# One pass over the up and down weights for the first two groups of positions, and an order in which every kind of piece has its own place and step

## The chip, the cores and the metric

The kernel runs on all 8 cores of one Trainium2 chip. Each core computes its own positions with the same program. The metric is device time in microseconds (us) of the slowest core. Before the change three runs gave a median of 961.13 us (959.80 to 963.23).

## The reference, cut to what matters

One layer of a decoder over 16,384 prompt positions and 1,024 sample positions, model width 1,024, hidden width 4,096:

```python
h   = rmsnorm(x, g_in)
q, k, v, u = split(h @ w_in)
attn = sink_attention(rope(q), rope(k), v)        # 8 heads of 64, window of 128
pool = pool_mix(u) @ pool_w                       # trailing means over 2/4/8/16
mix  = concat(rmsnorm(attn), rmsnorm(pool)) @ w_out
x   += rmsnorm(mix)
x   += rmsnorm(relu(rmsnorm(x) @ w_up) ** 2 @ w_down)
x   += sigmoid(x @ w_ple_gate + b) * (p @ w_ple)
```

The weights come as f32 and are used as bf16.

## The kernel before

**Groups.** A core has 17 tiles of 128 positions and a halo, in six groups. Group 0 has 256 columns (one prompt tile and the sample tile), groups 1 to 5 have 384. All activations are transposed: channels on the 128 partitions, positions along the free axis, so a projection is a run of matmuls `128x128` by `128xN` with N = 256 or 384.

**Pieces.** The work of a group is cut into pieces, named by kind, group and index. The first part of a group is the norm of x (`xs`, `xm`, `h`), the projections `q`, `k`, `v`, `u`, the pooling (`pool`, `pmm`), the attention (`qk`, `ex`, `pv`), the norms of the two halves of the mix (`cmP`, `cmA`, `ct`), the output projection `out` with its squares `oe`, and the residual with the next norm (`m2`, `m3`, `m4`, `m5`, `m6`). The second part is the MLP: 32 pieces `up` with `re` (relu and square), 32 pieces `down` with `fe` (copy and square), the norm (`dm`, `fr`, `x3`) and the gate (`gate`, `tn`). The sums of squares go to 128-row sums over TensorE (`stat_mm`, L525: `xm`, `cmP`, `cmA`, `m2`, `m5`, `dm`), and the adds for them run on POOL (L515).

**Order.** `order()` gives every piece a number and sorts. Each engine walks this one list and issues its own instructions of each piece, in order; waits between engines are semaphores. So whatever stands behind a waiting instruction on an engine waits too. In the kernel before, the numbers come from two tables with a shape for a whole first part, which is shifted from group to group, and a period for the second parts. The MLP of group g runs among the first part of group g+2.

**Weights.** `out`, `up`, `down` and `gate` come in blocks of 1,024 KB of bf16. Each is read as f32 and cast by a transfer of POOL's queue (L1210) into one of three ring slots, or early into `ring_x` or `ring_ff`, two buffers that serve other uses later. SP writes it back to memory (`scr_up` and the like), and each later group fetches it from there through SP's queue. The last two `down` blocks and the two `gate` blocks are cast from memory to memory (`cm`, L1230). `up` has 8 blocks of 4 pieces; `down` has 8 blocks, each one output tile over the whole hidden width. A slot is refilled after the last matmul on its block and, for a cast block, after the write-back.

**Buffers.** `xbuf` holds x of three groups, `h1T` the squared hidden activations of one group (32 tiles), `ff` the output of the MLP.

Of the kernel before, what the change touches and what calls it, by code (L numbers as in the profile page):

```python
# [6 lines left out]
F32 = mybir.dt.float32  # L7
BF16 = mybir.dt.bfloat16
# [28 lines left out]
CT = [4, 5, 6, 7, 0, 1, 2, 3]  # L37

# [15 lines left out]
def first_part(a, t, f, P, ahead):  # L54

    n, nt = len(steps(a)), len(RT[a])
    o = [(P["tab"] if a else TIME["tab0"], ("tab", a, 0)), (P["xm"], ("xm", a, 0)), (P["xm"] + 1, ("xr", a, 0)),
         (P["m2"], ("m2", a, 0)), (P["m2"] + 1, ("mr", a, 0)), (P["m5"], ("m5", a, 0)), (P["m5"] + 1, ("hr", a, 0)),
         (P["v"], ("v", a, 0)), (P["ve"], ("ve", a, 0)), (P["cmP"], ("cmP", a, 0)), (P["cmP"] + 1, ("cpr", a, 0)),
         (P["cmA"], ("cmA", a, 0)), (P["cmA"] + 1, ("car", a, 0))]  # L60
    for j, (kind, i) in enumerate((("q", 0), ("q", 1), ("k", 0))):
        o += [(P["q"] + P["q_step"] * j, (kind, a, i)), (P["qr"] + P["q_step"] * j, (kind + "r", a, i))]
    for c in range(8):
        o += [(P["xs"] + P["xs_step"] * c, ("xs", a, c)), (P["h"] + 0.65 * c, ("h", a, c)),
              (P["out"] + P["out_step"] * c, ("out", a, c)), (P["oe"] + P["out_step"] * c, ("oe", a, c)),
              (P["m3"] + P["m3_step"] * c, ("m3", a, c)), (P["m4"] + P["m3_step"] * c, ("m4", a, c)),
              (P["m6"] + 0.65 * c, ("m6", a, c))]
    for c in range(4):
        o += [(P["u"] + P["u_step"] * c, ("u", a, c)), (P["ue"] + P["u_step"] * c, ("ue", a, c)),
              (P["pool"] + P["pool_step"] * c, ("pool", a, c)), (P["pmm"] + P["pmm_step"] * c, ("pmm", a, c)),  # L70
              (P["pe"] + P["pmm_step"] * c, ("pe", a, c)), (P["ctP"] + 0.6 * c, ("ct", a, 4 + c)),
              (P["ctA"] + 0.6 * c, ("ct", a, c))]
    for j in range(2 * n):
        q = P["qk"] + P["qk_step"] * j
        o += [(q, ("qk", a, j)), (q + P["ex"], ("ex", a, j)), (q + P["mk"], ("mk", a, j))]
    for i in range(nt):
        for kind in ("pv", "pd", "pl", "pn", "ps", "pa"):
            o.append((P[kind] + P["pv_step"] * i, (kind, a, i)))
    return [(t + f * u - (ahead if p[0] in ("xs", "xm", "xr", "h") else 0), p) for u, p in o]


def second_part(g, up, ustep, dn, dstep, x3, gt, gstep):

    o = [(x3 - 2.5, ("dm", g, 0)), (x3 - 1.5, ("fr", g, 0))]
    for m in range(32):
        o += [(up + ustep * m, ("up", g, m)), (up + ustep * m + 1.7, ("re", g, m)), (dn + dstep * m / 4, ("down", g, m))]
    for c in range(8):
        o += [(dn + dstep * (c + 1) + 0.4, ("fe", g, c)), (x3 + 1.1 * c, ("x3", g, c)), (x3 + 1.8 + 1.1 * c, ("xb", g, c)),
              (gt + gstep * c, ("gate", g, c)), (gt + gstep * c + 1.7, ("tn", g, c))]
    return o  # L90


PACE = {
# [59 lines left out]
def build_nc():  # L153
# [49 lines left out]
    def cast_src(k, b):  # L203
        return full[k][b].rearrange("p (c n) -> p c n", c=2)
# [45 lines left out]

    o_pt = top[0]
# [76 lines left out]
    def rot_of(g, n):  # L328
# [10 lines left out]
    blocks = [(k, g, b // 4) for k, g, b in ORDER  # L339
              if k in ("out", "up", "down", "gate") and b % 4 == 0]  # L340
# [30 lines left out]
    s_acc = signal("acc", ring_sq)  # L371
# [49 lines left out]
    s_dn = signal("dn", pieces("fe"))  # L421
    s_ffc = signal("ffc", pieces("fe"))
# [40 lines left out]
    def mlp_free(ev):  # L463

        n = mlp.index(ev) - 3
        if n < 0:
            return s_init, 1
        k, g, i = mlp[n]
        if k == "up":
            return s_relu, s_relu.at[g, i]  # L470
        if k == "down":
            return s_sq, s_sq.at["fe", g, i]
        if k == "gate":
            return s_tanh, s_tanh.at[g, i]
        return s_mul, s_mul.at[g, i]
# [15 lines left out]
    def block_done(e, j):  # L491
        k, g, b = blocks[j]
        if k == "down":
            e.wait_ge(s_dn.sem, s_dn.at[g, b])
# [3 lines left out]
        if is_cast(blocks[j]):  # L498
            e.wait_ge(d_cv[k, b].sem, 16)
# [1005 lines left out]
```

## Time and profile before

| | |
|---|---|
| median of 3 runs | 961.13 us (959.80 to 963.23) |
| profiled execution, slowest core (4) | span 954.2 us; other cores 943.6 to 954.2 |
| TensorE busy | 810.5 us (85%) |
| VectorE / ScalarE / GpSimd busy | 495.0 / 404.0 / 410.6 us |
| mean granted TensorE clock, core 4 | 0.943 |
| bytes moved by transfers | 176.79 MB |

The span runs from the first to the last instruction. The profiled execution has no time of its own beside it; the median of the runs is 6.9 us longer than the span. PE is TensorE, DVE VectorE, ACT ScalarE, POOL GpSimd, SP SyncE. A granted clock of 1.00 is TensorE's higher level (2.4 GHz), 0.50 its lower one (1.2 GHz).

### The profile page before, as it was taken

The page shows a single profiled execution, that of the slowest core. Times are in us where ns is not written, and L with a number is a line of the kernel's source. Part 1 is how long each engine was busy: PE and PEld are TensorE (multiplying, and loading weights), DVE is VectorE, ACT ScalarE, POOL GpSimd, SP SyncE. Part 2 cuts the span into 40 slices and gives each one's busy share as a digit, 9 for nine tenths or more (in the row PEclk, how much of TensorE's full clock was granted, in tenths as well). Part 3 has the DMA queues.
Part 4 walks back from the last instruction along what each step waited for, and adds up shares of the span by engine and source line. Part 5 has one row for each costly group of instructions (what it writes and reads, how often), then busy time and mean ns, then how long its engine had stood idle before and what let it go on. Part 6 is the DMA issues. An engine that isn't in the chain of part 4 may idle for free.

```text
span 954.2 us, 17287 instructions; the slowest of 8 cores (943.6 to 954.2 us)
## 1 busy us (share of the span) xinstructions
PE 810.5 (85%) x5134; PEld 469.7 (49%) x5134; DVE 495.0 (52%) x883; ACT 404.0 (42%) x846; POOL 410.6 (43%) x464
## 2 busy tenths in 40 slices
PE   0746777968777899989999989999989999999965
PEld 0424434643554656445656445656445666656533
DVE  2767974788144454463756463756463540250062
ACT  3244454436235440645640645640645531341132
POOL 3145643465266320637630637630637421220165
PEclk9957869997998999999999999999999999999988
DMA  8999968998984672336742336752434766666852
GB/s 216 173 208 165 136 176 245 178 222 223 249 247 141 243 240 97 131 132 245 247 175 97 129 136 244 246 173 96 140 134 179 245 204 197 205 199 207 195 199 101
DMA packets 28185, 176.79 MB, mean 185 GB/s; under 512 B 4512, under 2 KB 5792, under 8 KB 9760
## 3 DMA queue, kind: packets, MB, share of 16 engines
q1 hardware_dynamic: 20368, 138.84, 43.4%
q0 software_dynamic: 7296, 35.98, 21.1%
q10 hardware_dynamic: 432, 0.86, 0.4%
q8 instruction: 46, 0.75, 0.3%
q14 instruction: 43, 0.35, 0.1%
HBM read 176.00 MB, written 32.90 MB: 219 GB/s over the span
## 4 chain that ended last, share of the span: by engine, by line
PE 55%; DVE 13%; DMA 11%; issue 9%; POOL 7%; ACT 4%; DVEq 0%; ACTq 0%; POOLq 0%; SPq 0%
PE ps L734 22%; PE ps L719 17%; PE ps L552 4%; DMA xbuf<-xin 3%; DMA ring<-scr_up 3%; PE ps L745 2%; DMA ring<-w_down 2%; PE ps L525 2%; PE ps L560 2%; POOL accX L515 2%; DMA ring<-scr_gate 2%; POOL accP L515 2%; PE ps L699 1%; DVE mixb L1158 1%; DMA ring<-w_up 1%
## 5 line engine op out<-in xcount | busy, mean ns | idle before, releaser
L734 PE MATMUL ps<-h1T,ring 128*128 128x384 bf16 (+1 forms) x1536 | 248.7, 318 | 8.1 <-DMA ring<-w_down 6.0
L719 PE MATMUL ps<-rot,ring 128*128 128x384 bf16 (+1 forms) x1440 | 235.7, 322 | 12.5 <-DMA ring<-scr_up 4.6
L734 PEld LDWEIGHTS ps<-h1T,ring 128*128 128x128 bf16 x1536 | 148.7, 98 | 100.6 <-issue 16.9
L719 PEld LDWEIGHTS ps<-rot,ring 128*128 128x128 bf16 x1440 | 140.1, 98 | 106.2 <-issue 23.6
L1178 DVE TENSOR_TENSOR h1T<-hr 128x384 bf16<-128x384 bf16 (+1 forms) x192 | 103.3, 546 | 134.9 <-ACT hr L913 134.4
L515 POOL TENSOR_TENSOR accB<-accB,sq 128x384 f32<-128x384 f32 (+1 forms) x42 | 43.0, 1023 | 275.9 <-ACT sq L773 275.3
L913 ACT ACTIVATE hr<-ps 128x384 bf16<-128x384 f32 (+1 forms) x192 | 88.3, 468 | 100.5 <-PE ps L719 92.9
L515 POOL TENSOR_TENSOR accP<-accP,sq 128x384 f32<-128x384 f32 (+1 forms) x102 | 104.2, 1022 | 32.5 <-ACT sq L773 28.2
L699 PE MATMUL ps<-catT,ring 128*128 128x384 bf16 (+1 forms) x352 | 63.7, 328 | 16.1 <-DVE catT L1152 8.9
L745 PE MATMUL ps<-rot,ring 128*128 128x384 bf16 (+1 forms) x384 | 68.7, 321 | 4.1 <-DMA ring<-scr_gate 2.4
L1266 POOL TENSOR_TENSOR xbuf<-xbuf,mixb 128x384 f32<-128x384 f32 (+1 forms) x48 | 49.2, 1029 | 43.9 <-DVE mixb L1158 43.9
L1158 DVE SCALAR_TENSOR_TENSOR mixb<-mixb,gcol,RX 128x384 f32<-128x384 f32 (+1 forms) x48 | 42.6, 906 | 36.8 <-ACT RX L765 36.8
L552 PE MATMUL ps<-rot,wi 128*128 128x384 bf16 (+1 forms) x288 | 54.5, 342 | 7.9 <-DVE rot L1041 5.3
L773 ACT ACTIVATE sq<-xbuf 128x384 f32<-128x384 f32 (+1 forms) x84 | 41.7, 509 | 41.7 <-POOL xbuf L1266 24.6
L1189 DVE SCALAR_TENSOR_TENSOR th<-th,ps 128x384 f32<-128x384 f32 (+1 forms) x48 | 25.4, 530 | 63.6 <-ACT th L945 63.6
L699 PEld LDWEIGHTS ps<-catT,ring 128*128 128x128 bf16 x352 | 34.5, 101 | 43.3 <-issue 26.7
L1270 POOL TENSOR_TENSOR ff<-ff,xbuf 128x384 f32<-128x384 f32 (+1 forms) x40 | 42.7, 1083 | 30.0 <-DVE ff L1183 30.0
L773 ACT ACTIVATE sq<-ps 128x384 f32<-128x384 f32 (+1 forms) x102 | 48.4, 475 | 13.6 <-PE ps L677 11.4
L745 PEld LDWEIGHTS ps<-rot,ring 128*128 128x128 bf16 x384 | 37.5, 99 | 31.0 <-issue 10.6
L515 POOL TENSOR_TENSOR accX<-accX,sq 128x384 f32<-128x384 f32 x35 | 35.6, 1017 | 35.5 <-ACT sq L773 30.3
L1276 POOL TENSOR_TENSOR ff<-ff,th 128x384 f32<-128x384 f32 (+1 forms) x40 | 38.3, 960 | 28.2 <-DVE th L1189 27.9
L823 ACT ACTIVATE ubuf<-ps 128x384 f32<-128x384 f32 (+1 forms) x24 | 11.3, 472 | 88.3 <-PE ps L560 83.2
(150 smaller groups left out, 1002.6 us busy)
## 6 DMA issues: line engine op xcount, KB each, us to landing
ring<-scr_dn SPq DMA_DIRECT2D x42, 1024.0 KB, 5.5
ring<-scr_up SPq DMA_DIRECT2D x40, 1024.0 KB, 6.7
ring<-scr_gate SPq DMA_DIRECT2D x12, 1024.0 KB, 5.0
ring<-scr_out SPq DMA_DIRECT2D x9, 1024.0 KB, 5.9
xbuf<-xin SPq DMA_DIRECT2D x5, 1536.0 KB, 8.5
ring<-w_down POOLq DMA_DIRECT2D x6, 1024.0 KB, 14.1
scr_dn<-ring SPq DMA_DIRECT2D x6, 1024.0 KB, 8.0
y<-ff POOLq DMA_DIRECT2D x16, 384.0 KB, 5.0
```

The costliest lines, as they stand in the source:

```text
L515: e.tensor_tensor(out=a[:, 0:n], in0=a[:, 0:n], in1=sq_of(ev)[:, 0:n], op=ALU.add).then_inc(s_acc.sem, 1)
L552: last = e.matmul(ps[:, pair + ab, 0:N - lo], lhsT=wi[:, a + ab, k, :], rhs=rot_of(g, N)[:, k, lo:N], start=(k == 0), stop=(k == 7))
L699: last = e.matmul(ps[:, 3 + i % 4, 0:M], lhsT=buf[:, (i % 4) * 1024 + k * 128:(i % 4) * 1024 + k * 128 + 128], rhs=v8(catT, M)[:, k, :], s ...
L719: last = e.matmul(ps[:, mlp_bank((kind, g, i)), 0:M], lhsT=buf[:, k * 512 + (i % 4) * 128:k * 512 + (i % 4) * 128 + 128], rhs=rot_of(g, M) ...
L734: last = e.matmul(ps[:, bank, 0:M], lhsT=buf[:, k * 128:(k + 1) * 128], rhs=h1T[:, k, 0:M], start=(k == 0), stop=(k == 31))
L745: last = e.matmul(ps[:, mlp_bank(("gate", g, i)), 0:M], lhsT=buf[:, (i % 4) * 1024 + k * 128:(i % 4) * 1024 + k * 128 + 128], rhs=rot_of(g ...
L773: e.activation(out=sq_of(ev)[:, 0:n], in_=src, func=AF.Square).then_inc(s_sq.sem, 1)
L913: e.activation(out=hr[n % 3][:, 0:M], in_=ps[:, mlp_bank(("up", g, i)), 0:M], func=AF.Relu).then_inc(s_relu.sem, 1)
L1158: e.scalar_tensor_tensor(out=v, in0=v, scalar=gcol[:, 24 + i:25 + i], in1=RX[:, 0:M], op0=ALU.mult, op1=ALU.mult).then_inc(s_mx.sem, 1)
L1178: e.tensor_tensor(out=h1T[:, i, 0:M], in0=h, in1=h, op=ALU.mult).then_inc(s_h1.sem, 1)
L1266: e.tensor_tensor(out=v, in0=v, in1=v8(mixb, M)[:, i, :], op=ALU.add).then_inc(s_x2.sem, 1)
L1270: e.tensor_tensor(out=v, in0=v, in1=x_real(g)[:, i, :], op=ALU.add).then_inc(s_x3.sem, 1)
```

## The change

Groups 0 and 1 take every `up` and `down` block from one load. The hidden width is done in two halves, because the activations of both groups have to be held: `h1a` and `h1b` have 16 tiles each. A `down` block of this pass holds two output tiles over half the hidden width. The first half's result is copied by ACT into `ff_sum` (new piece `fa`); the second half's is added to it by DVE, and ACT takes the squares from the sum. The adds for `xs` of group 0 stay on DVE and signal a semaphore of their own, x of group 2 is loaded by a piece `lx`, and POOL issues group 0's load of p behind `x3` of group 0.

```diff
+MERGED = (0, 1)
+ADD_DVE = {("xs", 0)}
...
+SPLIT = {"up": 16, "re": 16, "down": 8, "gate": 4, "tn": 4, "ct": 4}
...
+    ("out", 1, 0): (879.91, 0.209), ("oe", 1, 0): (813.906, 0.497),
...
+    for kind, g, n in families():
+        part = SPLIT.get(kind, n)
+        for i in range(n):
+            start, step = PLAN[kind, g, i // part]
+            o.append((start + step * (i % part), (kind, g, i)))
...
+    def first_use(k, b, of):
+
+        if k == "down":
+            h, c = b // 4, 2 * (b % 4)
+            return of[k][c:c + 2, :, 2048 * h:2048 * h + 2048].rearrange("c p n -> p c n")
...
+    def block_of(k, g, i):
+        return k, (0 if g in MERGED and k in ("up", "down") else g), i // 4
+
+    def last_of(j):
+        k, g, b = blocks[j]
+        return k, (MERGED[-1] if g in MERGED and k in ("up", "down") else g), 4 * b + 3
...
-        free = list(range(NRING))
-        if (k == "up" and g == 0) or (k == "out" and g < 2):
-            free = [0, 1] + ([] if 4 in place else [4]) + [3, 2]
+    EARLY = {("out", 0, 0): 0, ("out", 0, 1): 4, ("up", 0, 0): 3, ("up", 0, 1): 2, ("out", 1, 0): 0, ("out", 1, 1): 1}
+        free = [EARLY[k, g, b]] if (k, g, b) in EARLY else list(range(NRING))
...
+    def down_at(g, i):
+
+        if g in MERGED:
+            return i // 2, 8 * (i % 2), 16 * (i // 16), 16
+        return 8 + i // 4, 8 * (i % 4), 0, 32
...
+                elif kind == "fa":
+                    e.wait_ge(s_dn.sem, s_dn.at[g, i])
...
+                    e.activation(out=ff_sum(g, i), in_=ps[:, mlp_bank(("down", g, i)), 0:M],
+                                 func=AF.Copy).then_inc(s_ffa.sem, 1)
...
+                elif kind == "fe" and g in MERGED:
...
+                    e.tensor_tensor(out=ff_sum(g, i), in0=ps[:, mlp_bank(("down", g, 8 + i)), 0:M], in1=ff_sum(g, i),
+                                    op=ALU.add).then_inc(s_ffm.sem, 1)
...
-                if (kind, g, i) == ("up", 0, 5):
-                    block_done(e, place.index(4))
+                if kind == "lx":
+                    block_done(e, max(j for j in range(len(blocks)) if place[j] == 4))
                     load_x(2)
```

The table `PLAN` has a start and a step for each kind and group (the diff line above is one of some 250). In the order that it gives, the matmuls of TensorE stand as follows. First, the beginning of the merged pass: `rot_46` and `rot_47` are the normed activations of groups 0 and 1, `ring_111` to `ring_113` the three slots, and `rot_48` begins the first part of group 2. Of the changed kernel:

```order
61 L861 MATMUL ps<-rot_46,ring_113 128x256 x32
62 L861 MATMUL ps<-rot_46,ring_111 128x256 x32
63 L861 MATMUL ps<-rot_46,ring_112 128x256 x16
64 L667 MATMUL ps<-accP,ones_f 128x384
65 L861 MATMUL ps<-rot_46,ring_112 128x256 x16
66 L861 MATMUL ps<-rot_47,ring_ff 128x384 x32
67 L861 MATMUL ps<-rot_47,ring_113 128x384 x32
68 L861 MATMUL ps<-rot_47,ring_111 128x384 x24
```

Before, group 0's `down` was followed by group 1's `up` on blocks that were loaded again:

```order
146 L734 MATMUL ps<-h1T,ring_108 128x256 x32
147 L525 MATMUL ps<-accB,ones_f 128x256
148 L719 MATMUL ps<-rot_47,ring_106 128x384 x32
149 L719 MATMUL ps<-rot_47,ring_107 128x384 x24
150 L525 MATMUL ps<-accP,ones_f 128x384
```

So the `up` of group 1 now stands right behind a half `up` of group 0 and reads the same four buffers.

Second, the first part of group 4 on TensorE, from its last projection to `out`. Before, `down` matmuls (L734) of group 2 stand between its `qk` (L613) and `pmm` (L677):

```order
281 L734 MATMUL ps<-h1T,ring_106 128x384 x24
282 L613 MATMUL ps<-qT,kT_69 128x2x128 x4
283 L734 MATMUL ps<-h1T,ring_107 128x384 x8
284 L613 MATMUL ps<-qT,kT_69 128x2x128 x4
285 L677 MATMUL ps<-rT,pw 128x384
286 L734 MATMUL ps<-h1T,ring_107 128x384 x8
287 L613 MATMUL ps<-qT,kT_68 128x512 x4
288 L677 MATMUL ps<-rT,pw 128x384
```

After, no matmul of another group stands there; `qk` is L755, `pmm` L819, `v` L711 and the `pv` pair L780 and L803, up to `out` (L841) and the `up` of group 3 (L861), of which the last rows are shown:

```order
303 L711 MATMUL ps<-wi,rot_47 128x128 x24
304 L819 MATMUL ps<-rT,pw 128x384
305 L755 MATMUL ps<-qT,kT_73 128x2x128 x8
306 L819 MATMUL ps<-rT,pw 128x384
307 L755 MATMUL ps<-qT,kT_72 128x512 x4
...
326 L667 MATMUL ps<-accP,ones_f 128x384
327 L667 MATMUL ps<-asum,ones_f 128x384
328 L841 MATMUL ps<-catT,ring_112 128x384 x32
329 L841 MATMUL ps<-catT,ring_113 128x384 x32
330 L861 MATMUL ps<-rot_46,ring_111 128x384 x32
```

The first parts of groups 2, 3 and 5 have `up` and `down` matmuls of another group between their `qk` and `pv`; that of group 4 has none.

Third, POOL at the end of group 1's first part. The casts of `up` blocks 2 and 3 into slots 0 and 1 stand behind the last adds of `oe` of group 1 (`accP`), since these slots hold its `out` blocks:

```order
68 L657 TENSOR_TENSOR accP<-accP,sq_89 128x384
69 L657 TENSOR_TENSOR accP<-accP,sq_87 128x384
70 L657 TENSOR_TENSOR accP<-accP,sq_88 128x384
71 L1375 DMA ring_111<-w_up 128x4096
72 L1375 DMA ring_112<-w_up 128x4096
73 L1430 TENSOR_TENSOR xbuf_44<-xbuf_44,mixb 128x384 x3
```

Before, three `up` blocks were cast at the start, and the fourth was issued ahead of the adds of group 2's `xs` (`accX`):

```order
70 L1253 AFFINE_SELECT PT_58<-PT_58 128x4x128
71 L1250 AFFINE_SELECT PT_56<-PT_56 128x4x128 x2
72 L1210 DMA ring_107<-w_up 128x4096
73 L1233 DMA wp<-w_ple 128x2048
74 L1195 DMA peT<-pein 128x512
75 L515 TENSOR_TENSOR accX<-accX,sq_84 128x384
```

Two casts that were early or in the middle of the start are now issued behind `out` of group 1. SP issues 16 block fetches fewer: group 1's `up` and `down` blocks.

## Rows read from the trace of the kernel before

**Rows 1.** The page, span in 40 slices: PE, granted clock, DMA.
```profile
PE   0746777968777899989999989999989999999965
PEclk9957869997998999999999999999999999999988
DMA  8999968998984672336742336752434766666852
```

**Rows 2.** Windows of core 4, among them the period from down(1) to down(2).
```profile
core 4: us, PE busy (x) PEld busy (x) DVE busy (x) ACT busy (x) POOL busy (x), PEclk, DMA share, GB/s
0.00:300.00 300.00, 201.27 (x1402) 120.61 (x1403) 185.21 (x348) 124.15 (x278) 142.82 (x176) 0.84 0.91 199
300.00:900.00 600.00, 573.69 (x3544) 330.68 (x3542) 289.72 (x512) 263.24 (x538) 236.70 (x255) 1.00 0.55 181
352.45:495.44 142.99, 135.28 (x835) 76.21 (x833) 79.95 (x134) 69.49 (x140) 67.44 (x72) 1.00 0.49 172
```

**Rows 3.** The page, costliest groups: down and up matmuls.
```profile
L734 PE MATMUL ps<-h1T,ring 128*128 128x384 bf16 (+1 forms) x1536 | 248.7, 318 | 8.1 <-DMA ring<-w_down 6.0
L719 PE MATMUL ps<-rot,ring 128*128 128x384 bf16 (+1 forms) x1440 | 235.7, 322 | 12.5 <-DMA ring<-scr_up 4.6
```

**Rows 4.** Timeline of PE: the states from which the sum is made.
```profile
140.63 3.71 PE L719 MATMUL ps<-rot,ring_ff 128*128 128x256 bf16 x32
291.75 1.19 PE L525 MATMUL ps<-accB,ones_f 128*128 128x256 f32 x2 [7.18 <-POOL accB L515]
352.45 3.74 PE L734 MATMUL ps<-h1T,ring 128*128 128x384 bf16 x22
495.44 2.76 PE L734 MATMUL ps<-h1T,ring 128*128 128x384 bf16 x16
743.91 33.96 PE L719 MATMUL ps<-rot,ring 128*128 128x384 bf16 x208
```

**Rows 5.** Timeline of PE: the last pmm(0), q(1), and out(1).
```profile
60.96 0.37 PE L677 MATMUL ps<-rT,pw 128*128 128x256 bf16 x1 [4.44 <-DVE ubuf L1108]
90.25 1.16 PE L552 MATMUL ps<-rot,wi 128*128 128x384 bf16 x5
139.19 0.62 PE L661 MATMUL ps<-PT,vE 128*64 128x512 bf16 x4 [0.84 <-DVE catT L1128]
149.00 0.98 PE L699 MATMUL ps<-catT,ring 128*128 128x384 bf16 x5
```

**Rows 6.** Timeline, group 0 from m2 on PE to the last m6 on DVE.
```profile
96.07 1.06 PE L525 MATMUL ps<-accP,ones_f 128*128 128x256 f32 x2
115.36 1.08 PE L525 MATMUL ps<-accP,ones_f 128*128 128x256 f32 x2 [0.69 <-POOL accP L515]
125.39 4.75 DVE L1164 SCALAR_TENSOR_TENSOR rot<-xbuf,gcol,RA 128x256 bf16<-128x256 f32 x8
```

**Rows 7.** Timeline of POOL: issue of up block 3, and of ten later casts.
```profile
134.47 0.59 POOL L1210 DMA_DIRECT2D ring<-w_up  x1
162.93 0.57 POOL L1210 DMA_DIRECT2D ring<-w_up  x1
...
260.12 0.57 POOL L1210 DMA_DIRECT2D ring<-w_down  x1 [5.45 <-PE ps L699]
```

**Rows 8.** DMA issues: count, KB of each, median us to landing.
```profile
ring<-scr_up SPq DMA_DIRECT2D x40, 1024.0 KB, 6.7
ring<-w_down POOLq DMA_DIRECT2D x6, 1024.0 KB, 14.1
scr_dn<-ring SPq DMA_DIRECT2D x6, 1024.0 KB, 8.0
```

**Rows 9.** Windows of 10 us in the uncovered first part of group 1.
```profile
110.00:120.00 10.00, 5.46 (x37) 1.97 (x34) 8.74 (x13) 5.57 (x13) 7.77 (x10) 0.77 1.08 143
120.00:130.00 10.00, 5.76 (x24) 1.56 (x23) 9.48 (x14) 5.50 (x10) 7.05 (x9) 0.50 0.75 274
130.00:140.00 10.00, 8.71 (x49) 3.79 (x48) 6.07 (x14) 5.60 (x12) 4.06 (x7) 0.70 0.44 86
```

More of the change, by code:

```diff
@@ L51, in steps @@
     return out
[L54 to L79, printed above, removed]
@@ L82, in second_part @@
[L82 to L90, printed above, removed]
@@ new lines, in families @@
+def families():
+    out = []
+    for g in range(NG):
+        n, nt = 2 * len(steps(g)), len(RT[g])
+        for kind in ("tab", "xm", "xr", "v", "ve", "k", "kr", "cmP", "cpr", "cmA", "car", "m2", "mr", "m5", "hr", "dm", "fr"):
+            out.append((kind, g, 1))
+        out += [("q", g, 2), ("qr", g, 2)]
+        out += [(kind, g, 4) for kind in ("u", "ue", "pool", "pmm", "pe")]
+        out += [(kind, g, 8) for kind in ("xs", "h", "ct", "out", "oe", "m3", "m4", "m6", "fe", "x3", "xb", "gate", "tn")]
+        out += [(kind, g, n) for kind in ("qk", "ex", "mk")]
+        out += [(kind, g, nt) for kind in ("pv", "pd", "pl", "pn", "ps", "pa")]
+        out += [(kind, g, 32) for kind in ("up", "re", "down")]
+        if g in MERGED:
+            out.append(("fa", g, 8))
+    out += [(kind, 0, 1) for kind in ("esk", "pwp", "wpl", "wpp", "so", "old", "tbs", "tbc")]
+    return out + [("cm", 0, 4), ("lx", 2, 1)]
@@ L723, in _ @@
                 elif kind == "down":
[L724 to L736 removed]
+                    d, k0, kb, nk = down_at(g, i)
+                    bank = mlp_bank((kind, g, d))
+                    if k0 == 0:
+                        ring_wait(block_of("down", g, i))
+                        free, value = mlp_free((kind, g, d))
+                        e.wait_ge(free.sem, value)
+                    buf = ring[place[blocks.index(block_of("down", g, i))]]
+                    col = 128 * nk * (d % 2) if g in MERGED else 0
+                    for k in range(k0, k0 + 8):
+                        if d % 8 == 0:
+                            e.wait_ge(s_h1.sem, s_h1.at[g, kb + k])
+                        last = e.matmul(ps[:, bank, 0:M], lhsT=buf[:, col + k * 128:col + (k + 1) * 128],
+                                        rhs=h1_of(g, kb + k), start=(k == 0), stop=(k == nk - 1))
+                    if k0 + 8 == nk:
                         last.then_inc(s_dn.sem, 1)
@@ L914, in _ @@
                                  func=AF.Relu).then_inc(s_relu.sem, 1)
+                elif kind == "fa":
+                    e.wait_ge(s_dn.sem, s_dn.at[g, i])
+                    if i == 0 and g:
+                        block_done(e, max(j for j in range(len(blocks)) if place[j] == 3))
+                    if (g, i) == (0, 4):
+                        e.wait_ge(s_tabv.sem, s_tabv.last)
+                        e.wait_ge(s_tabs.sem, s_tabs.last)
+                    e.activation(out=ff_sum(g, i), in_=ps[:, mlp_bank(("down", g, i)), 0:M],
+                                 func=AF.Copy).then_inc(s_ffa.sem, 1)
+                elif kind == "fe" and g in MERGED:
+                    e.wait_ge(s_ffm.sem, s_ffm.at[g, i])
+                    square(ev, ff_sum(g, i), M)
                 elif kind == "fe":
-                    e.wait_ge(s_dn.sem, s_dn.at[g, i])
-                    bank = mlp_bank(("down", g, i))
+                    e.wait_ge(s_dn.sem, s_dn.at[g, 8 + i])
+                    bank = mlp_bank(("down", g, 8 + i))
                     if i == 0 and g == NG - 1:
@@ L920, in _ @@
                         e.wait_ge(s_dm.sem, s_dm.at[g - 1])
-                    elif i == 0 and g:
+                    elif i == 0:
                         e.wait_ge(d_y.sem, d_y.at[g - 1, 6])
                         e.wait_ge(s_dm.sem, s_dm.at[g - 1])
-                    elif i == 0:
-                        block_done(e, max(j for j in range(len(blocks)) if place[j] == 3))
                     e.activation(out=v8(ff_of(g), M)[:, i, :], in_=ps[:, bank, 0:M], func=AF.Copy).then_inc(s_ffc.sem, 1)
@@ L1220, in _ @@
                 if is_cast(blocks[j]) and before[j] >= 0:
-                    k, g, b = blocks[before[j]]
-                    casts.setdefault(seq[seq.index((k, g, 4 * b + 3)) + 2], []).append(j)
+                    casts.setdefault(seq[seq.index(last_of(before[j])) + 2], []).append(j)
             for kind, g, i in ORDER:
```

217 lines of the change are left out of this document (137 added, 80 removed), and 95 rows, old and new, of tables (PACE, PACE0, PLAN, TIME).

## The prediction

> **What bounds the kernel now.** I read the slices of the span first. TensorE stands at 9 tenths and a full clock from about a third of the span on; before that it is at 6 to 8 with a clock of 5 to 9, while the transfers are busy at 8 and 9 [rows 1]. By windows: 201.3 us of PE work in the first 300 us, at a mean clock of 0.84 and a DMA share of 0.91; 573.7 us in the next 600, at 1.00 and 0.55 [rows 2]. So there are two kernels: a loading stage of 300 us that loses 99, and a steady stage in which TensorE is the bound. The costliest groups agree: `down` 248.7 us and `up` 235.7 us of PE time, with idle times ahead of them of only 8.1 and 12.5 [rows 3]. Sixteen fetches fewer are therefore worth nothing by themselves: in the steady stage, where DMA has half its time free, a fetch is hidden, and the fetches of group 1 lie there or at its edge. What can pay is that TensorE gets work that needs no new block while the f32 weights still arrive.
>
> The prices: a matmul of 384 columns is 33.96/208 = 0.163 us, one of 256 is 3.71/32 = 0.116 [rows 4]. An MLP half of 256 matmuls is 41.8 us for groups 1 to 5, and 29.7 for group 0. `up` and `down` together: 83.6 and 59.4.
>
> **A state to compare.** I measure both kernels at the end of the MLPs of groups 0 and 1 with the first part of group 2 done. Before, group 0's end is the `dm` at 291.75, which waited 7.18 us for POOL's adds, and group 1's `up` follows it at about 292.7 [rows 4]. Its MLP alone is 83.6 us, so the equal state is 292.7 + 83.6 = 376.3. What remains after it is the same work in both kernels: two gates, the first parts of groups 3 to 5, four MLPs.
>
> **Start to the normed input of group 1's MLP.** In the order after, the state scores of group 0 no longer stand behind the `pmm` that waited 4.44 us for DVE [rows 5]; tables and stat adds moved with them, and I take 7 us off everything to `q` of group 1 (bounds 0 and 10, the idle there being that one wait and some smaller ones). So `q` of group 1 comes at 83 in place of 90.25. Group 1's first part keeps its own length, since nothing covers it in either kernel up to its `pv`; its last `pv` row of before begins at 139.19 and `out` at 149.00, with `up` of group 0 in between [rows 5]. After: last `pv` at 132, `out` near 141, with both blocks already in slots. Its 64 matmuls are 10.4 us, and waits for `ct` some 2 to 3: its end is near 154, its last `oe` add with it. From `m2` to the last `m6`, group 0 needed 96.07 to 125.39 + 4.75 = 130.1, or 34.1 us [rows 6]. The `m5` sum stood at 115.36, and DVE did pooling until 125.39, some 7 to 8 us longer than the chain asked; without that it is 26 to 27 (384 columns in place of 256 make POOL's sixteen ops longer, less other work on DVE makes it shorter). I take 178 for the whole of the normed input, between 174 and 184.
>
> **What this puts at risk.** The `up` blocks 2 and 3 are cast only behind the last `oe` add of group 1, near 152, where before three were cast at the start and the fourth was issued at 134.47 [rows 7]. A cast lands in about 14.1 us [rows 8], two at once by the observed spacing (below) in up to 22: 166 to 174. That is before 178, so it costs nothing on the path as long as the norm chain is longer than the landing; if the chain were gone, it would be 12 to 20 us of waiting.
>
> **The merged pass.** `up` of group 1, first half: 128 matmuls, 20.9 us, on four blocks that are present: 178 to 199. What is left is three quarters of both MLPs, 0.75 x (83.6 + 59.4) = 107.2 us, and the first part of group 2. For that I take the period from one `down` to the next, 143.0 us [rows 4] with a busy PE for 135.3 of them at clock 1.00 [rows 2]: less 83.6 of MLP and 13.0 of gate (80 matmuls of 0.163) there remain 46.4, its waits included. End: 199 + 107 + 46 = 352.
>
> Does the weight stream keep up? Before, ten casts were issued between 162.93 and 260.12 [rows 7], one in 10.8 us, at a DMA share near 1. After, ten casts remain from about 188, when `up` of group 1 frees its first slot, and two blocks come from memory at 6.7 us. At 10.8 us that ends at 188 + 9 x 10.8 + 14 = 299, and two fetches more 313: ahead of 352. A merged block holds TensorE for 32 x (0.163 + 0.116) = 8.9 us, and with group 2's first part 107 + 46 over 12 blocks gives 12.8 us for each. So the stream has 2 us of slack for each block. A slot's own circle is 14.1 to land and the longer of use and write-back (8.0 to 12.8), 22 to 27 us; over three slots 7.4 to 9.0. Both fit, the first not by much. The gain of this stage is 376 - 352 = 24 us, between 8 (input at 184, some 10 us of block waits) and 36 (input at 174, no waits in group 2's part).
>
> `fa` and the adds of `fe` are 32 more instructions on ACT and DVE, of the kind and size of half a microsecond, beside 154 us of matmuls; they cost nothing unless a PSUM bank waits for one, then under 5 us in all, which the bounds hold.
>
> **What is lost later.** Group 4's first part stands uncovered: after its `v`, TensorE meets no MLP matmul until group 3's `up`. The nearest rows are group 1's, uncovered in the same way. From 110 to 140 PE was busy for 5.46, 5.76 and 8.71 us, at clocks 0.77, 0.50 and 0.70 [rows 9]. At full clock that work is 5.46 x 0.77 + 5.76 x 0.50 + 8.71 x 0.70 = 13.2 us, so 30 us passed for 13.2: a loss of 16.8. From the last `pv` to `out` there are 9 us more [rows 5], of which a sum or two is work: 8. Then `out` starts at a low clock, 2. Together 27, between 15 (DVE is free of rope tables and of group 0's norms then; the DMA is calm) and 34. Before, such a first part cost 46.4 less its work of about 36, or 10. Net 17.
>
> Against that hold the other way: `out` of group 3 now stands behind `dm` of group 2, and `out` of group 5 behind `dm` of group 3; a `dm` that has nothing ahead of it waited 7.18 us for POOL [rows 4]. Two of them cost 0 to 14 against before; the first part's own sums, which stand there too, wait at the same time, so I take 2. Loads of x and p that moved are covered by more than 80 us of matmuls: 0, and 4 if the p load binds the first gate.
>
> **A rule against the change.** In 120 to 130, PE was busy for 58% and its granted clock was 0.50, the lower level, after a stretch of matmuls with waits between them at 0.77 [rows 9]. The Trainium skill ("TensorE: Matmul & The Clock Gate", section "HAM oscillation — how this bites in real kernels") says that a wait between bunches of matmuls sends the array back to its lower clock, and that each bunch then begins slow. The trace agrees in this stretch. By the rule the gap would take the clock of all its matmuls, not half of them: the last rival below, worked out from the rows.
>
> **Sum.** 954.2 - 24 + 17 + 2 = 949.2 us of span. The median of the runs shown is 6.9 above the profiled span, so about 955 us as measured, 0.6% faster.
>
> **Rivals.** One per cent hangs on two large terms of opposite sign, so each of their ends is a case.
> - *The weight stream sets the merged pass* (slower). If a block takes 14 us and more in place of 10.8, because each slot's cast waits for its write-back while that waits behind other writes, twelve blocks end the pass at 188 + 12 x 15 = 368, with the last use and group 1's sums 376: nothing is gained, and 19 us are lost: 973 of span, 980. It decides from (352 - 188)/12 = 13.7 us for a block on. For it: casts landed in 14.1 us, and the transfers stood at 8 or 9 tenths in nine of the first ten slices [rows 1]. Against it: 10.8 was reached with nearly as much other traffic, and `up` of group 1 now needs none.
> - *The gap is small* (much faster). Group 4's first part has DVE and POOL almost to itself, loses 15, and the pass ends at 342: 954.2 - 34 + 5 + 2 = 927, or 934. Against it: DVE's chain of pooling and qk is most of group 1's gap, and it is no shorter for group 4.
> - *It doesn't move* (same). The stage gains 19 and the gap takes it: 961. The saved fetches are hidden in either kernel.
> - *The clock stays low through the gap* (slower). All of the 13.2 us of matmuls at the lower level make 26.4 busy in place of 19.9, and `out` of group 4 takes 20.8 in place of 10.4: 949 + 6.5 + 8.4 (2 of it are in the sum) = 964, or 971. For it: 0.50 in one window [rows 9]. Against it: 0.77 and 0.70 beside it.
>
> **How the numbers follow.** Chances: forecast 0.50 (own range 943 to 966), much faster 0.18, same 0.10, weight stream 0.15, clock 0.07. A measurement of this kernel can tell 0.3%, so faster ends at 958.2 and slower begins at 964.0. Of the forecast's half, 0.35 lies under the first, 0.07 between, 0.08 above. Faster: 0.35 + 0.18 + 0.02 of the neutral case's edge = 0.55; slower: 0.08 + 0.15 + 0.07 + 0.01 = 0.31; same 0.14. The range reaches from the small gap to the slow stream: 928 to 980.
>
> **What would show it.** Right: the normed input of group 1 ends at 174 to 184; group 1's `up` runs 21 us without a wait; the last `down` of group 1 ends near 352 (group 0's half in front of it); in the merged pass the waits for `w_down` and `w_up` sum to less than 10 us; a window of some 30 us near group 4's `qk` with a PE share under 0.7 and a clock under 1. Wrong: that end past 362, waits for casts over 15 us, or no dent at group 4.

## The result and the profile after

| | before | changed |
|---|---|---|
| median (4 runs each, same chip) | 962.18 us (959.80 to 964.30) | 981.13 us (979.61 to 985.71) |
| ratio to before, 95% interval | | 1.0202 (1.0173 to 1.0232) |
| span of the profiled execution, slowest core | 954.2 us (core 4) | 980.2 us (core 7) |
| bytes moved | 176.79 MB | 160.01 MB |

The changed kernel is 2% slower, where 0.6% faster was forecast; its time lies just outside the range. Some executions show a lower granted clock on one die and take longer: ratios and intervals leave them out, medians count them. The two spans differ by 26.0 us and the medians by 19.0: the changed kernel's profiled execution took 981.77 us, 1.6 more than its span, while the 954.2 of the kernel before lies 8.0 under its median. The account by stages below is one of spans. The slices of the page (busy tenths, granted clock, DMA) answer to [rows 1]:

```profile
PE   0748677799998888989988857999999799989976
PEclk9957769799999989999998966999999999989988
DMA  7999975375979946846244401541545645545672
```

TensorE stands at 8 or 9 tenths from the ninth slice on, where before it did so from the fourteenth; the transfers stay high up to the fourteenth slice, before up to the twelfth. New is the dent in slices 24 and 25: PE at 5 and 7, the clock at 6, DMA at 0 and 1. The same by windows of core 7, which are the merged pass from group 1's `up` on, the MLP of group 2 with the first part of group 3 and two gates, the gap, the MLP of group 3 with the first part of group 5, and the rest:

```profile
186.00:363.40 177.40, 166.25 (x1135) 107.49 (x1136) 73.72 (x161) 68.68 (x151) 57.91 (x66) 0.97 0.73 155
363.40:509.90 146.50, 135.08 (x847) 78.64 (x846) 71.24 (x138) 69.82 (x141) 67.82 (x81) 0.98 0.57 189
509.90:611.50 101.60, 77.12 (x384) 36.64 (x385) 72.44 (x112) 53.52 (x100) 60.92 (x63) 0.78 0.26 94
611.50:724.20 112.70, 109.61 (x689) 62.45 (x686) 69.14 (x123) 51.81 (x107) 43.58 (x46) 1.00 0.44 155
724.20:980.20 256.00, 229.67 (x1338) 133.41 (x1338) 85.98 (x132) 88.34 (x181) 97.22 (x98) 0.95 0.53 183
```

Columns as in [rows 2]: PE, PEld, DVE, ACT and POOL busy, clock, DMA share, GB/s. In the window of 101.6 us DVE is busy for 72.4 and PE, at a clock of 0.78, for 77.1; nearly all of TensorE's waits there end on DVE or ACT. The costliest groups answer to [rows 3] (L861 `up`, L877 `down` of groups 2 to 5):

```profile
L861 PE MATMUL ps<-rot,ring 128*128 128x384 bf16 (+1 forms) x1472 | 243.8, 327 | 25.9 <-ACT hr L1056 18.9
L877 PE MATMUL ps<-h1T,ring 128*128 128x384 bf16 x1024 | 171.6, 326 | 0.0
```

`up` now idles 25.9 us ahead of its matmuls, 18.9 of it for relu on ACT, where it idled 12.5, 4.6 of it for fetches. Timeline of PE, core 7, to be set against [rows 4, 5]:

```profile
65.42 0.37 PE L819 MATMUL ps<-rT,pw 128*128 128x256 bf16 x1 [7.39 <-DVE ubuf L1261]
88.91 2.76 PE L694 MATMUL ps<-rot,wi 128*128 128x384 bf16 x16
157.18 0.88 PE L667 MATMUL ps<-accP,ones_f 128*128 128x384 f32 x2 [1.48 <-POOL accP L657]
167.13 4.17 PE L861 MATMUL ps<-rot,ring 128*128 128x256 bf16 x24 [3.55 <-DMA ring<-w_up]
186.22 4.00 PE L861 MATMUL ps<-rot,ring_ff 128*128 128x384 bf16 x12 [1.50 <-DVE rot L1317]
347.90 5.11 PE L877 MATMUL ps<-h1a,ring 128*128 128x256 bf16 x32 [5.92 <-DMA ring<-scr_dn]
363.24 0.59 PE L667 MATMUL ps<-RF,ones_f 128*128 128x256 f32 x2
599.54 12.16 PE L841 MATMUL ps<-catT,ring 128*128 128x384 bf16 x60 [0.93 <-DVE catT L1305]
724.19 0.88 PE L667 MATMUL ps<-accB,ones_f 128*128 128x384 f32 x2 [1.71 <-POOL accB L657]
784.71 2.72 PE L861 MATMUL ps<-rot,ring 128*128 128x384 bf16 x8 [5.53 <-ACT hr L1056]
875.08 3.36 PE L861 MATMUL ps<-rot,ring 128*128 128x384 bf16 x10 [4.21 <-ACT hr L1056]
```

The merged pass ends at 363.4 (the state that the prediction put at 376.3 before): 12.9 us gained. On the other seven cores it ends at 356.4 to 361.4. The `dm` of group 3 is an equal state too (MLPs 0 to 3 done, the first part of group 5 done up to `out`), and stood before here:

```profile
705.99 0.88 PE L525 MATMUL ps<-accB,ones_f 128*128 128x384 f32 x2 [0.97 <-ACT RA L762]
```

So the middle takes 724.2 - 363.4 = 360.8 us in place of 706.0 - 376.3 = 329.7, 31.1 more, and the rest 256.0 in place of 248.2, 7.8 more. 954.2 - 12.9 + 31.1 + 7.8 = 980.2.

Of the middle, the gap of 101.6 us holds `out` of groups 3 and 4, one gate and group 4's first part. Before, a period of 143.0 us less the MLP's 83.6 leaves 59.4 for gate, first part and one `out`; the second `out` is 10.4: 69.8. By this estimate the gap costs 31.8 more.

### The profile page after: what moved, and what is told of

Same layout as the page of the kernel before. It is cut to its first block, busy times and chain, and to the rows that moved or that the text cites. A ratio compares the mean times of both kernels' runs of the same rounds, so it can differ in the third digit from the quotient of the medians.

```text
span 980.2 us, 17379 instructions; the slowest of 8 cores (968.6 to 980.2 us)
## 1 busy us (share of the span) xinstructions
PE 829.4 (85%) x5134; PEld 478.5 (49%) x5134; DVE 494.3 (50%) x899; ACT 409.8 (42%) x849; POOL 414.4 (42%) x464
## 2 busy tenths in 40 slices
DMA packets 28121, 160.01 MB, mean 163 GB/s; under 512 B 4256, under 2 KB 5536, under 8 KB 13600
## 4 chain that ended last, share of the span: by engine, by line
PE 56%; DVE 14%; DMA 11%; issue 8%; ACT 5%; POOL 3%; DVEq 0%; ACTq 0%; POOLq 0%; SPq 0%
PE ps L877 21%; PE ps L861 14%; PE ps L841 5%; PE ps L888 3%; PE ps L694 3%; PE ps L667 3%; DVE mixb L1311 2%; PE ps L702 2%; DMA ring<-w_down 2%; DMA wi<-w_in 2%; DMA ring<-scr_dn 2%; PE ps L755 2%; DMA xbuf<-xin 1%; DMA scr_dn<-ring 1%; DVE rot L1194 1%
## 5 line engine op out<-in xcount | busy, mean ns | idle before, releaser
L861 PE MATMUL ps<-rot,ring 128*128 128x384 bf16 (+1 forms) x1472 | 243.8, 327 | 25.9 <-ACT hr L1056 18.9
L861 PEld LDWEIGHTS ps<-rot,ring 128*128 128x128 bf16 x1472 | 146.1, 100 | 121.2 <-issue 40.1
L877 PE MATMUL ps<-h1T,ring 128*128 128x384 bf16 x1024 | 171.6, 326 | 0.0
L877 PEld LDWEIGHTS ps<-h1T,ring 128*128 128x128 bf16 x1024 | 98.9, 98 | 69.7 <-issue 6.1
L1335 DVE TENSOR_TENSOR h1T<-hr 128x384 bf16<-128x384 bf16 x128 | 58.4, 467 | 100.8 <-ACT hr L1056 94.1
L657 POOL TENSOR_TENSOR accB<-accB,sq 128x384 f32<-128x384 f32 x35 | 36.3, 1038 | 134.8 <-ACT sq L916 134.8
L888 PE MATMUL ps<-rot,ring 128*128 128x384 bf16 (+1 forms) x384 | 73.5, 337 | 7.3 <-ACT rot L1088 3.8
L841 PE MATMUL ps<-catT,ring 128*128 128x384 bf16 (+1 forms) x352 | 65.4, 341 | 3.6 <-DVE catT L1305 3.2
L1442 POOL TENSOR_TENSOR ff<-ff,th 128x384 f32<-128x384 f32 (+1 forms) x40 | 39.8, 997 | 46.5 <-DVE th L1354 45.9
L694 PE MATMUL ps<-rot,wi 128*128 128x384 bf16 (+1 forms) x288 | 51.7, 331 | 6.6 <-DVE rot L1194 4.2
L888 PEld LDWEIGHTS ps<-rot,ring 128*128 128x128 bf16 x384 | 39.2, 103 | 36.9 <-issue 17.7
L1317 DVE SCALAR_TENSOR_TENSOR rot<-xbuf,gcol,RA 128x384 bf16<-128x384 f32 (+1 forms) x48 | 30.8, 694 | 42.8 <-ACT RA L908 42.8
L841 PEld LDWEIGHTS ps<-catT,ring 128*128 128x128 bf16 x352 | 36.2, 103 | 32.6 <-issue 12.2
L1001 ACT ACTIVATE PT<-ps 128x512 bf16<-128x512 f32 (+1 forms) x44 | 35.7, 812 | 33.6 <-PE ps L755 29.8
L1311 DVE SCALAR_TENSOR_TENSOR mixb<-mixb,gcol,RX 128x384 f32<-128x384 f32 (+1 forms) x48 | 47.0, 1020 | 4.2 <-ACT RX L908 4.2
## 6 DMA issues: line engine op xcount, KB each, us to landing
scr_up<-ring SPq DMA_DIRECT2D x7, 1024.0 KB, 10.4
```

The source lines that it names most:

```text
L657: e.tensor_tensor(out=a[:, 0:n], in0=a[:, 0:n], in1=sq_of(ev)[:, 0:n], op=ALU.add).then_inc((s_accv if ev[0:2] in ADD_DVE else s_acc).sem, 1)
L694: last = e.matmul(ps[:, pair + ab, 0:N - lo], lhsT=wi[:, a + ab, k, :], rhs=rot_of(g, N)[:, k, lo:N], start=(k == 0), stop=(k == 7))
L841: last = e.matmul(ps[:, 3 + i % 4, 0:M], lhsT=buf[:, (i % 4) * 1024 + k * 128:(i % 4) * 1024 + k * 128 + 128], rhs=v8(catT, M)[:, k, :], s ...
L861: last = e.matmul(ps[:, mlp_bank((kind, g, i)), 0:M], lhsT=buf[:, k * 512 + (i % 4) * 128:k * 512 + (i % 4) * 128 + 128], rhs=rot_of(g, M) ...
L877: last = e.matmul(ps[:, bank, 0:M], lhsT=buf[:, col + k * 128:col + (k + 1) * 128], rhs=h1_of(g, kb + k), start=(k == 0), stop=(k == nk - 1))
L888: last = e.matmul(ps[:, mlp_bank(("gate", g, i)), 0:M], lhsT=buf[:, (i % 4) * 1024 + k * 128:(i % 4) * 1024 + k * 128 + 128], rhs=rot_of(g ...
```

## The experiments

Each ratio is to runs of the kernel before that were taken beside the experiment; their medians are 955.4 to 958.0 us, lower than the 962.18 above. In the cuts of `PLAN`, entries stand without the rest of their lines.

**1. The rest of the run: eight DVE operations in a row.** DVE ahead of the two waits at 784.71 and 875.08 of the changed kernel:

```profile
772.43 10.48 DVE L1311 SCALAR_TENSOR_TENSOR mixb<-mixb,gcol,RX 128x384 f32<-128x384 f32 x8
782.84 2.74 DVE L1335 TENSOR_TENSOR h1T<-hr 128x384 bf16<-128x384 bf16 x4
864.52 8.76 DVE L1348 SCALAR_TENSOR_TENSOR ff<-ff,gcol,RF 128x384 f32<-128x384 f32 x8 [0.99 <-ACT RF L908]
873.21 2.74 DVE L1335 TENSOR_TENSOR h1T<-hr 128x384 bf16<-128x384 bf16 x4
```

All eight `m3` of group 5, and later all eight `x3` of group 4, stand ahead of the relu squares of group 4's and 5's `up`; with `hr` full, ACT stops, then TensorE. The edit moves only these, one at a time between the relu squares:

```diff
-("m3", 5, 0): (2588.25, 1.399)
+("m3", 5, 0): (2628.1, 0.446)
...
-("x3", 4, 0): (2731.509, 2.055)
+("x3", 4, 0): (2774.503, 0.018)
```

> The changed kernel with two entries of the table altered: the eight m3 of group 5 and the eight x3 of group 4 no longer stand as blocks of 10.5 and 8.8 us on DVE between two re of an up pass, but one after every second re. Theory (the blocks on DVE hold back the relu slots, and up(4) and up(5) wait 5.5 and 4.2 us with 4 us of low clock behind them): 12 to 14 us less, about 967 us. Rival (TensorE would wait there anyway, for ring blocks or a later norm): the two waits come back under another name and the time stays within 3 us of 981.

Measured: 963.85 us, ratio 1.0076 (1.0047 to 1.0104). Its core 7 (span 960.3 us):

```profile
719.20 0.88 PE L667 MATMUL ps<-accB,ones_f 128*128 128x384 f32 x2 [1.71 <-POOL accB L657]
766.23 20.96 PE L861 MATMUL ps<-rot,ring 128*128 128x384 bf16 x128
```

128 matmuls of `up` now run without a wait, and from `dm` of group 3 to the end it is 960.3 - 719.2 = 241.1 us, 15 less than 256.0 and 7 less than before the change. That the two blocks in DVE's queue caused those waits is shown; by the ratios they were some 12 us of the 19 that the changed kernel lost against before.

**2. The gap, priced in the kernel before.** No merged pass; the first part of group 4 is put wholly behind the MLP and gate of group 2:

```diff
-        s = T["s1"] + T["period"] * (g - 1)
+        s = T["s1"] + T["period"] * (g - 1) + (80 if g == 3 else 0)
...
-        o += first_part(g + 2, s + T["a"], T["f"], PACE, T["p"])
+        o += first_part(g + 2, s + T["a"] + (85 if g == 2 else 0), T["f"], PACE, T["p"])
-    s = T["s1"] + 3 * T["period"]
+    s = T["s1"] + 3 * T["period"] + 80
```

> The kernel before, computing all that it computed, with one move: the first part of group 4 stands wholly behind the MLP and the gate of group 2 and ahead of the MLP of group 3, so that no MLP covers it, as in the changed kernel. It prices the uncovered first part without a merged pass. By the forecast's price (27 us of loss where a covered first part has 10): 17 us longer, near 975, ratio 1.018. By the trace after (42 us of loss where 8 to 10 were): 32 to 34 us longer, near 991, ratio 1.034. Rival: the loss of the changed kernel there has another cause (its buffers or its order of the chains), and the gap alone costs under 10 us here.

Measured: 1002.72 us, ratio 1.0483 (1.0446 to 1.0521), longer than either theory said. Core 2, the slowest:

```profile
548.10 1.62 PE L525 MATMUL ps<-accX,ones_f 128*128 128x384 f32 x2 [12.04 <-POOL accX L515]
619.99 12.10 PE L699 MATMUL ps<-catT,ring 128*128 128x384 bf16 x60 [0.94 <-DVE catT L1152]
748.06 0.88 PE L525 MATMUL ps<-accB,ones_f 128*128 128x384 f32 x2 [0.96 <-ACT RA L762]
```

`dm` of group 3 stands 748.1 - 706.0 = 42.1 us later than before (core for core 36.2 to 50.2, the mean 42.6). 12.0 of it is the wait for the first norm's adds, the same on all eight cores, which the shift made late as well and which the changed kernel doesn't have. If all of it is taken off, 30.1 are left as the price of a first part without cover, beside the changed kernel's 31.8 and the forecast's 17. Other work may have used some of the 12.0, so the agreement isn't shown to the last us. `out` of group 4 reads the same in both: 60 matmuls in 12.1 us.

**3. Filling the gap: group 3's `up` among group 4's attention.** Four orders of the changed kernel. The first lets `up` 3 run between group 4's `qk` and `pv`; the second also puts the norm chain of group 3 first on POOL, DVE and ACT; the third also has `out` of group 4 inside that `up`; the fourth joins the second, with gates in between, to experiment 1. The core of the edits (of the first and the second order):

```diff
-("up", 3, 0): (2142.253, 0.278), ("up", 3, 1): (2158.829, 0.038)
+("up", 3, 0): (1934.0, 1.2), ("up", 3, 1): (1962.0, 2.4)
...
-("m2", 3, 0): (1736.419, 0.0)
+("m2", 3, 0): (1729.0, 0.0)
...
-("m3", 3, 0): (1855.924, 1.089)
+("m3", 3, 0): (1746.0, 0.3)
```

> The changed kernel with group 3's up pieces placed between the qk, pv and norm pieces of group 4's first part (ACT and DVE pieces moved with them, m6 of group 3 ahead of it), everything before that point as it is. Theory (group 4's first part costs because nothing covers it): up can start at 587 when its normed input is there, in place of 611, and fills the idle time from then on: 8 to 14 us less, about 970. Rival (the chain from out of group 3 to its normed input is what lasts, and cover behind it moves nothing, or the re pieces hold back the attention on DVE): within 3 us of 981, or more.

> As the kernel with up(3) in between, and the chain from out of group 3 to its normed input goes first on POOL, DVE and ACT: the oe adds ahead of the x3 adds of group 2, h of group 4 ahead of x3 and of the rope table, m3 and m4 ahead of rope, pooling and the second half of the gates, with q, k and gate as TensorE's work meanwhile. Theory (the dent at group 4 is a matter of order alone): the normed input is ready near 560 in place of 587, 30 to 45 us less than the changed kernel, 936 to 951, faster than the kernel before by 1 to 2.5%. Rival (POOL and DVE share what they can do, and the chain lasts as long whatever its place): 970 or more.

> The kernel that put up(3) between the pieces of group 4 was 992 us, and its rows show where that went: out of group 4 had moved behind all 32 up pieces, so its catT wait (1.6), its oe adds (2.4) and the xs adds of group 5 queued behind them on POOL (7.3) stood open. Here out of group 4 stands between the 22nd and the last up piece, all else as there. Theory (cover of group 4 is worth 8 to 14 us, and the rest of that run was the open queue): 968 to 976. Rival (up pieces between the attention steps hold back the attention, and that is the price): 985 or more.

> The changed kernel with the two DVE queues mended as in the first run (963.9), and the stretch at group 4 in a new order: on POOL, DVE and ACT the norm chain of group 3 (m2, m3, m4, m5, m6) goes ahead of the x3 adds, the gates of group 2 and the pooling of group 4, with the rope table behind h; on TensorE half of up(3) with the gates, then the other half between qk, pv and out of group 4. Theory (order alone makes the dent; the chain is 30 us of DVE and POOL work and its normed input can be ready near 550): 20 to 30 us less than 964, so 934 to 944, under the kernel before. Rival (VectorE and GpSimd slow each other so that the chain takes its 50 us in any order): 955 or more.

Measured: 992.08 (ratio 1.0368, 1.0338 to 1.0398); 1008.33 (1.0545, 1.0522 to 1.0569); for the third a single time that counts, 996.16, so no interval; 1.0324 (1.0295 to 1.0353) for the fourth. The three with a ratio are slower than the kernels that they start from. From `dm` of group 2 to `dm` of group 3 the changed kernel takes 213.8 to 216.0 us over its cores, the first order 227.6 to 230.2, the third 234.7 to 235.7 (cores 4 to 7): so the third is no better either. The first, core 6:

```profile
577.32 2.72 PE L861 MATMUL ps<-rot,ring 128*128 128x384 bf16 x8 [3.84 <-DVE rot L1317]
638.30 0.32 PE L841 MATMUL ps<-catT,ring 128*128 128x384 bf16 x1 [1.56 <-DVE catT L1305]
653.43 1.11 PE L667 MATMUL ps<-accP,ones_f 128*128 128x384 f32 x2 [2.36 <-POOL accP L657]
661.85 1.62 PE L667 MATMUL ps<-accX,ones_f 128*128 128x384 f32 x2 [7.31 <-POOL accX L657]
```

`up` does fill the attention from 577 on, but the `m2` and `xs` chains behind `out`, which `up` had covered at the end of the gap, now wait in its place (1.56, 2.36 and 7.31). The third order was to close these, and there the last of them is 9.22. With the chain first (second order, core 4), another wait takes over:

```profile
540.24 5.28 PE L694 MATMUL ps<-rot,wi 128*128 128x384 bf16 x16 [14.39 <-DVE rt L1211]
```

`k` of group 4 waits 14.39 us for rope, which stands on DVE behind the norm of group 3. So in these orders moving the cover moved the hole. The wait for `accX`, the adds for the first norm of group 5, is 7.3 to 9.2 us in all four, and none of them moved those adds on POOL. An order that does was not tried, and that no order can fill the gap isn't shown.

**4. Filling the start.** The first part of group 2 (norm, q, k, u in the first edit, norm and q in the second) is pulled ahead into the wait for group 1's normed input, 157 to 186 (entries of the second edit):

```diff
-("h", 2, 0): (997.746, 1.082)
+("h", 2, 0): (881.0, 0.1)
...
-("q", 2, 0): (1021.77, 3.739)
+("q", 2, 0): (886.0, 12.0)
```

> The changed kernel with the norm of x and the q, k and u projections of group 2 moved ahead, to where TensorE waits for the normed input of group 1 (157 to 186 us). Theory (order sets the start; TensorE was half idle there): the merged pass ends 8 to 12 us earlier, about 970. Rival (the stream of weights sets the end of the merged pass once it has less other work in it): the end of the pass stays within 3 us of 363, the waits for cast blocks grow by 8 to 12 us, and the time stays within 3 us of 981.

> The changed kernel with the norm of group 2 and its two q projections moved ahead of group 1's normed input, as in the earlier run, but with out of group 1 no longer behind the xs sums of group 2, and only q's rope moved (in the gap of DVE before m6). In that run the pass after the normed input was 19 us shorter, but the input came 15 us later. Theory (the merged pass is TensorE's work and not the weight stream): the input of group 1 comes at 186 to 190, the pass is 10 us shorter, the time 972 to 977. Rival (stream): the pass keeps its 177 us from input to end, and the time is 981 to 985.

Measured: 1.0333 (1.0275 to 1.0390) and 1.0262 (1.0215 to 1.0309). In the first edit (cores 0 to 3) group 1's `up` starts 19.5 to 21.4 us later than on the same cores of the changed kernel, and the pass ends at 358.8 to 374.3, which is 1.6 to 15.2 later. In the second (all cores) it starts 5.9 to 13.5 later, and the pass ends between 1.8 earlier and 10.7 later. So nothing was gained: with the pulled work ahead of it, group 1's normed input came later, and neither ratio is better than 1.0202. The pass itself shortened, to 157.5 to 168.4 and 166.4 to 171.7 us from 173.3 to 177.0, and the waits for blocks in it (5.8 to 13.5 and 4.4 to 8.7 us, in the changed kernel 5.6 to 10.6) did not grow by the 8 to 12 that the rival of the stream asked for. With TensorE busy for 166.25 of 177.40 us there, the pass follows its matmuls more than the rate of blocks.

**5. Why group 1's norm chain is long.** The changed kernel, DVE and POOL, two rows of each:

```profile
163.00 1.43 DVE L1311 SCALAR_TENSOR_TENSOR mixb<-mixb,gcol,RX 128x384 f32<-128x384 f32 x1
165.36 1.34 DVE L1311 SCALAR_TENSOR_TENSOR mixb<-mixb,gcol,RX 128x384 f32<-128x384 f32 x1
165.24 1.04 POOL L1430 TENSOR_TENSOR xbuf<-xbuf,mixb 128x384 f32<-128x384 f32 x1
166.25 1.30 POOL L657 TENSOR_TENSOR accP<-accP,sq 128x384 f32<-128x384 f32 x1
```

Each of eight tiles takes 2.3 us, POOL's two adds end to end. Either POOL is the bound, or DVE and POOL hold each other up. First edit: the adds of squares go to DVE; second: also the adds into x, together with experiment 1.

```diff
-ADD_DVE = {("xs", 0)}
+ADD_DVE = {("xs", 0), ("m4", 1)}
...
```

> The changed kernel with the seven adds of squares of group 1's m4 on DVE in place of POOL (the order moved by two tiles so that DVE does not wait for each square). Theory: POOL bounds the chain from m3 to m6 of group 1, with two adds per tile (1.04 + 1.30 = 2.34 us, 18.4 us for all); with one add per tile the chain takes some 12, group 1's up begins near 180 in place of 186.2, and the run ends 5 to 6 us earlier, near 975. Rival: what bounds the chain is that DVE and POOL slow each other (m3 took 1.35 us beside POOL and 0.61 alone in other places); then the adds take about what they save, up of group 1 begins within 1.5 us of 186.2, and the time is 979 to 982.

> The changed kernel with the two moves of DVE work (m3 of group 5, x3 of group 4) that saved 12 us of span in the first run, and with the whole chain of group 1 from m3 to the squares' sums off POOL: DVE does the adds into x and the adds of squares. If DVE and POOL slow each other, DVE alone needs about 0.6 + 0.6 + 0.6 us per tile and some relu squares, 14 to 16 us for eight tiles in place of 18.4, so group 1's up begins 3 to 4 us earlier than 182.5 to 186.2 and the ratio to the kernel before is 1.000 to 1.005. Rival: the start of group 1's up does not carry through to the end, since the casts of the weights then set the merged pass; the ratio stays at 1.006 to 1.010.

Measured: 974.34 us, ratio 1.0191 (1.0135 to 1.0247), not to be told from 1.0202 (the theory's 975 is met only because all times beside it are lower); and 961.89 us, ratio 1.0052 (1.0027 to 1.0076), not clearly below experiment 1's 1.0076. From the `m2` sum to group 1's `up` the chain takes 28.3 to 29.0 us on the eight cores of the changed kernel, 26.2 to 27.0 with the first edit, 24.2 to 26.8 with the second. So POOL alone is not the bound: 1.7 us came back (mean over the cores) where that theory had 5 to 6. DVE of the second edit, core 7, where POOL does nothing for the chain:

```profile
160.84 0.61 DVE L1311 SCALAR_TENSOR_TENSOR mixb<-mixb,gcol,RX 128x384 f32<-128x384 f32 x1
161.37 0.55 DVE L1317 TENSOR_TENSOR xbuf<-xbuf,mixb 128x384 f32<-128x384 f32 x1
164.24 0.55 DVE L657 TENSOR_TENSOR accP<-accP,sq 128x384 f32<-128x384 f32 x1
```

The same `m3` operation takes 0.61 us here and 1.34 beside POOL. The best of these kernels, the last, is 0.5% slower than the kernel before.

## Why the prediction was wrong, point by point

**What bounds the kernel** fits: 16.8 MB fewer moved, and the steady stage took no less time for it. No run separates the fetches from the rest of the change.

**Start to the normed input of group 1** (forecast 178, measured 186.2 on core 7 and 180.8 to 187.3 over the eight, four of them outside its bounds). The 7 us off everything to `q` were 1.3 (88.91 against 90.25): the `pmm` that waited 4.44 for DVE waits 7.39 now. Moving the score work ahead of it on TensorE moved no work off DVE, whose pooling sets it. `out` still ended as forecast, near 155. What came behind it was mis-sized: some 31 us in place of 24. The `m2` sum began at 157.18, 3 us behind the 154 of the forecast; from it the chain took 28.8 (to 185.97) in place of 26 to 27; and the prediction's own terms, 154 and 26 to 27, give 180 to 181 and not the 178 that it took. I took 8 us off group 0's 34.1 for an idle DVE and nearly nothing for POOL's adds of 384 columns beside DVE; experiment 5 shows the two engines slowing each other.

**The merged pass.** Up to group 1's half `up` done it lost 3 us more (24.1 in place of 20.9, at a granted clock of 0.91); the rest took 153.1 us, 153 forecast. That this met so closely is in part luck, since 10.6 us of it were waits for blocks, for which the sum had no term. The gain of 12.9 in place of 24 is thus the late input and the clock: 8.2 + 3.2. On core 7 the pass ended past 362, which the prediction named as a sign of its being wrong. Of the waits 4.7 us were for casts, where the sign of being right allowed 10, and 5.92 for a fetch; over the eight cores all waits for blocks sum to 5.6 to 10.6. The weight stream did not set the pass (experiment 4), so that rival, though its time of 980 was nearly met, had the wrong mechanism. The casts behind `oe` cost 3.55 and 1.47 us ahead of group 0's `up`, in the shadow of the chain, as forecast.

**The gap: the step that failed most.** Priced at 27 less 10, or 17, it costs 31.8, and experiment 2 finds 30.1 without a merged pass. What failed is its extent. Three windows of the gap, core 7:

```profile
509.90:565.00 55.10, 45.57 (x254) 25.24 (x254) 45.86 (x69) 27.52 (x53) 39.94 (x40) 0.91 0.43 153
565.00:597.00 32.00, 18.14 (x66) 4.65 (x67) 23.88 (x40) 18.79 (x32) 15.99 (x19) 0.57 0.00 1
597.00:611.50 14.50, 13.41 (x65) 6.75 (x64) 2.69 (x5) 7.21 (x16) 4.98 (x5) 0.78 0.19 72
```

The dent from `qk` to the last `pv` is where the prediction put it, and 32 us wide. By its own reckoning (busy time by the clock is the work) the last two windows hold 18.14 x 0.57 + 13.41 x 0.78 = 20.8 us of work in 46.5, a loss of 25.7: the 27 that it took from group 1's rows [rows 9] were right for them. Left out are the 55 us ahead: `out` of group 3, the gate of group 2 and the projections of group 4 stand without cover too, at a clock of 0.91 with 45.57 us busy, a loss of 13.6. A covered first part lost 143.0 - 135.3 = 7.7 us by [rows 2], not 10; the "work of about 36" is 38.7 by these rows. 25.7 + 13.6 - 7.7 = 31.6.

The low clock is a good part of this: TensorE is busy for 77.1 us with work of about 62.3, 15 of the loss, and idle for 24.5. How much a full clock would have given back no run shows, since TensorE waited for DVE and ACT there as well. As the prediction stated it, the rival of the clock was too strong: `out` of group 4 took 13.4 us busy, not 20.8. The Trainium skill ("TensorE: Matmul & The Clock Gate", "HAM oscillation — how this bites in real kernels") says that waits between bunches of matmuls bring the lower clock; the 0.57 of the dent agrees in kind.

**The waits of `dm`**, at 2 us: right, 1.71 each for groups 2 and 3.

**What had no term**: DVE's order around groups 4 and 5, 7.8 us net, found by experiment 1 (it gives back some 12 of the total). The order of the changed kernel was read on TensorE, POOL and SP only; DVE's rows show eight operations in a piece ahead of relu squares.

In all, 949.2 was forecast for a span of 980.2: 11 us of gain missed, 12 of middle (31.1 against 19), 8 of the rest. The step from span to time was off as well: 949.2 + 6.9 is 956.1, not 955, and for the changed kernel the median is 0.9 above the span, which hides some 6 us of the miss.

## What to carry to other kernels

Work that is shared between two groups is also cover that is taken from a third: before merging, count which dependent stretch loses the independent matmuls that hid it, and mark where that stretch begins and ends, and price all of it. Here 30 us of a neighbour priced its middle rightly, and half of its length had no price. When a table of numbers moves, read every engine's new order for runs of operations ahead of one that frees a buffer; two such runs cost here as much as the merge gained. Fetches saved in a stage where DMA has half its time free showed no gain here.

## What the runs showed of the hardware

In group 1's chain DVE and POOL slow each other: `m3` of 384 columns on DVE took 0.61 us with POOL idle and 1.34 to 1.43 beside its adds, whose own 0.99 became up to 1.31. The Trainium skill ("SBUF — State Buffer", "Who interferes with whom") states that a DVE instruction with two SBUF inputs contends with a GpSimd instruction that reads SBUF; the rows agree. Giving DVE the work of POOL shortened that chain of 28.4 us by 1.7 and 2.7 (means over the cores, experiment 5).
